# Experts taken by four: gate and up products of two pairs, one block of scatter, turns and gather, then both down products

**Profile.** One profiled execution on the slowest core, in us unless ns is written; L12 is line 12 of the kernel. 1 busy time (PEld: TensorE's weight loads), 2 busy tenths in 40 slices (PEclk: granted clock), 3 DMA queues, 4 the chain that ended last, 5 costly groups with the idle time before them and its releaser, 6 DMA issues.

```text
span 2057.2 us, 21454 instructions
## 1 busy us (share of the span) xinstructions
PE 1996.5 (97%) x8126; PEld 1097.3 (53%) x8126; DVE 897.8 (44%) x1829; ACT 372.1 (18%) x767; POOL 91.4 (4%) x171
## 2 busy tenths in 40 slices
PE   8999999999999999799999999989998999999997
PEld 5556666545766658554443444447765434444442
DVE  3354552345355327856776666661534110111102
ACT  2321000033100010121111111112333111111111
POOL 1021110001111000000000000000001000000000
PEclk9999999999999999999999999999999999999999
DMA  7427885333588751629999999993244999999995
GB/s 266 143 103 270 313 297 206 137 123 123 194 316 299 264 179 67 248 77 418 428 427 427 428 428 427 428 375 119 92 164 164 386 412 427 427 427 427 426 427 224
DMA packets 110993, 593.09 MB, mean 288 GB/s; under 512 B 16823, under 2 KB 21430, under 8 KB 85046
## 3 DMA queue, kind: packets, MB, share of 16 engines
q1 hardware_dynamic: 97846, 541.48, 65.7%
q0 software_dynamic: 13056, 50.33, 6.4%
HBM read 590.74 MB, written 1.05 MB: 288 GB/s over the span
## 4 chain that ended last, share of the span: by engine, by line
PE 89%; DMA 4%; DVE 4%; POOL 1%; issue 1%; ACT 1%; SPq 0%; POOLq 0%; DVEq 0%; ACTq 0%
PE bank L1146 30%; PE bank L802 11%; PE bank L815 11%; PE bank L1029 7%; PE bank L738 6%; PE bank L1130 6%; PE bank L1137 5%; DMA ring<-in_moe_w_up 3%; PE bank L941 3%; PE bank L1049 3%; PE bank L850 1%; PE bank L1263 1%; DMA seventh<-in_moe_w_up 1%; POOL rstd L663 1%; PE bank L1281 1%
## 5 line engine op out<-in xcount | busy, mean ns | idle before, releaser
L1146 PE MATMUL bank<-ring,work 128*64 128x512 f32 x2336 | 636.2, 594 | 5.5 <-DMA ring<-in_moe_w_up 4.4
L1146 PEld LDWEIGHTS bank<-ring,work 128*64 128x64 f32 x2336 | 202.2, 137 | 323.4 <-issue 323.0
L2438 DVE SCALAR_TENSOR_TENSOR work<-work 128x512 f32<-128x512 f32 x384 | 258.6, 745 | 5.1 <-DVE work L2435 4.9
L802 PE MATMUL bank<-hT,ring 128*128 128x256 f32 x1024 | 223.4, 379 | 0.7 <-ACT hT L1421 0.7
L815 PE MATMUL bank<-ring,work 128*128 128x512 f32 x512 | 222.5, 593 | 0.0
L802 PEld LDWEIGHTS bank<-hT,ring 128*128 128x128 f32 x1024 | 194.7, 190 | 32.4 <-issue 6.9
L2442 DVE SCALAR_TENSOR_TENSOR work<-work,bank 128x512 f32<-128x512 f32 x32 | 21.9, 685 | 393.2 <-ACT work L1618 393.2
L2167 DVE SCALAR_TENSOR_TENSOR work<-ring,seventh,work 128x512 f32<-128x512 f32 x168 | 126.3, 752 | 136.5 <-DMA ring<-in_ada_w 131.3
L1146 PE MATMUL bank<-seventh,work 128*64 128x512 f32 x400 | 176.6, 594 | 0.0
L815 PEld LDWEIGHTS bank<-ring,work 128*128 128x128 f32 x512 | 97.3, 190 | 115.4 <-issue 114.7
L1029 PE MATMUL bank<-hT,ring 128*128 128x256 f32 x608 | 137.3, 388 | 0.4 <-ACT hT L1535 0.4
(11 more groups left out here) (391 smaller groups left out, 1664.2 us busy)
## 6 DMA issues: line engine op xcount, KB each, us to landing
ring<-in_moe_w_gate SPq DMA_DIRECT2D x54, 2048.0 KB, 17.3
ring<-in_moe_w_down SPq DMA_DIRECT2D x47, 2048.0 KB, 20.3
ring<-in_moe_w_up SPq DMA_DIRECT2D x45, 2048.0 KB, 20.1
ring<-in_ada_w POOLq DMA_DIRECT2D x48, 1024.0 KB, 9.1
ring<-in_w_up SPq DMA_DIRECT2D x16, 2048.0 KB, 12.9
ring<-in_w_down SPq DMA_DIRECT2D x16, 2048.0 KB, 10.3
ring<-in_w_in SPq DMA_DIRECT2D x10, 2048.0 KB, 8.2
seventh<-in_moe_w_gate SPq DMA_DIRECT2D x10, 2048.0 KB, 20.8
```

Source lines behind the costliest of these rows:

```text
L802: last = pe.matmul(B(4 + b)[:, (c % 2) * S:(c % 2) * S + S], w[:, k, c * P:c * P + P], hT[:, k, :], start=(k == 0), stop=(k == DT - 1))
L1146: last = pe.matmul(b[h, :], x[:, k, h], rows_of(i, j + e, k)[:, c0:c0 + 512], start=(k == 0), stop=(k == kk - 1))
L2438: mo.do(dve.scalar_tensor_tensor(fl(bias[:, h]), mask_b, rbt[:, bass.ds(12 * bk + h, 1)], fl(bias[:, h]), ALU.mult, ALU.add))
```

**Timings so far.**

- runs of the kernel: 2060.52 us median of 3 (2058.84 to 2065.08)
- profiled execution: 2059.16 us, of which its span (first to last instruction) 2057.2 us
- PE busy: 1996.5 us, 97% of the span
- DVE, ACT, POOL busy: 897.8 us (44%), 372.1 us (18%), 91.4 us (4%)
- first expert layer: from 912.8 us (first product) to 1371.3 us (end of the last down)
- second expert layer: from 1590.7 us to 2042.8 us

**Computes.**

```python
# 256 tokens of 1024 columns, 32 experts in 4 groups of 8, hidden width 512, float32
p_group = softmax(xf @ wr_g + br_g); p_top, g_sel = top_k(p_group, 1)
fine = (xf @ wr_e + br_e) of the chosen group
e_val, e_sel = top_k(fine, TOP_E)                      # two experts for each token
gate = p_top * softmax(e_val)
y_rows = (silu(xb @ w_gate[e]) * (xb @ w_up[e])) @ w_down[e]   # for the rows of each expert
out[token] += y_rows * gate
```

**Modification.** The quad is written in another order. PE now does g and u of pair 0, g and u of pair 1, then one block: the scatter of both pairs of the preceding quad, the transposes of both pairs' hidden values, all four gate transposes and the next quad's gather; then d of pair 0 and d of pair 1. The first quad has no scatter at all, and the memsets to zero are gone. In the last quad pair 0 of that quad is scattered between the two downs, and pair 1 at the end. The units of a quad are loaded in the new order (`unit_of`): g, u, g, u, d, d. Both pairs' values live at once, so `aa`, `aTe`, `ye` and `pgT` exist twice; `aTe` takes the places of `th` and `zz`, and the second `ye` and `pgT` lie in `hT` (first layer) or in the finished bias tables (second layer). The down products go into banks U, G, T, X. ACT and DVE follow in the new order.

```diff
-aa = region(4096, 512)
-aTe = region(4608, 512).rearrange("p (k n) -> p k n", k=4)
+aa = [region(4096, 512), region(4608, 512)]
+aTe = [ap.rearrange("p (k n) -> p k n", k=4) for ap in (th, zz)]
 zeros = region(4608, 128)
-ye = region(5120, 1024)
-pgT = region(6144, 256)
+flatT = hT[:, :, :].rearrange("p k s -> p (k s)")
+ye = [[region(5120, 1024), flatT[:, 0:1024]], [region(5120, 1024), work[:, 6144:7168]]]
+pgT = [[region(6144, 256), flatT[:, 1024:1280]], [region(6144, 256), work[:, 7168:7424]]]
...
+def unit_of(j):
+    w = j % 12
+    kind, half = (2, (w - 8) // 2) if w >= 8 else (w // 2 % 2, w // 4)
+    pair = 2 * (j // 12) + half
+    return kind, pair, 2 * pair + j % 2
+
 def unit_used(j, pairs):
-    kind = j % 6 // 2
-    return ("g_filled", "u_filled", "y_filled")[kind], (pairs + j // 6) * (1, 1, 2)[kind] + (2, 2, 4)[kind]
+    kind, pair, _ = unit_of(j)
+    return ("g_filled", "u_filled", "y_filled")[kind], (pairs + pair) * (1, 1, 2)[kind] + (2, 2, 4)[kind]
...
-            own.do(pool.memset(pgT, 0.0))
-            own.do(pool.memset(ye, 0.0))
...
+        def scatter(pairs, ends=None):
+
+            for t in range(TT):
+                for j in pairs:
+                    for hf in range(2):
+                        if ends is not None and t == 0:
+                            pe.wait_ge(m["y_drained"], ends + hf)
+                        last = pe.matmul(B(2 * t + hf), pgT[i][j][:, t * P:t * P + P], ye[i][j][:, 512 * hf:512 * hf + 512],
+                                         start=False, stop=True, skip_group_check=True)
+                        if ends is not None and j == 1:
+                            last.then_inc(m["last_scatter"], 1)
...
+        def down(j, unit, hf):
+            for k in range(4):
+                last = product(((U, G), (T, X))[j][hf], aTe[j], unit, k, 4, 512 * hf)
+            last.then_inc(m["y_filled"], 1)
+
+        def quad(q, it, qd):
+
+            more, pr = qd < QUADS - 1, 2 * it
+            hidden(q, it, qd, 0)
+            hidden(q, it, qd, 1)
+            if qd > 0:
+                pe.wait_ge(m["pg_drained"], it + 1)
+                pe.wait_ge(m["y_drained"], 2 * pr + 2)
+                scatter((0, 1))
+            hidden_turned(pr, 0)
+            hidden_turned(pr, 1)
+            pe.wait_ge(m["pickg_ready"], it + 1)
+            gates_turned(it)
+            if more:
+                pe.wait_ge(m["p_ready"], it + 2 + i)
+                gather(0, U)
                 pe.wait_ge(m["at_drained"], pr + 1)
-                units_landed(unit + 4, q)
-            for k in range(4):
-                last = product((G, U)[hf], aTe, unit + 4, k, 4, 512 * hf)
-            last.then_inc(m["y_filled"], 1)
-
-        def quad(q, it, qd):
-
-            more = qd < QUADS - 1
+                gather(1, T)
+                pe.wait_ge(m["at_drained"], pr + 2)
+                gather(2, X)
+                pe.wait_ge(m["pg_drained"], it + 2)
+                gather(3, G)
             for j in range(2):
-                pr, unit = 2 * it + j, 12 * qd + 6 * j
-                hidden(q, it, qd, j)
-                pe.wait_ge(m["pg_drained"], pr + 1)
-                scatter(0)
-                hidden_turned(pr)
-                scatter(1)
-                if j == 0:
-                    pe.wait_ge(m["pickg_ready"], it + 1)
-                gates_turned(it, j)
-                down(q, pr, unit, 0)
-                if more and j == 1:
-                    pe.wait_ge(m["p_ready"], it + 2 + i)
-                    pe.wait_ge(m["pg_drained"], pr + 2)
-                    gather(0, X)
-                    gather(1, T)
-                    pe.wait_ge(m["xt_drained"], 4 * it + 5)
-                    gather(2, X)
-                    pe.wait_ge(m["xt_drained"], 4 * it + 6)
-                    gather(3, T)
-                down(q, pr, unit, 1)
+                unit = 12 * qd + 8 + 2 * j
+                pe.wait_ge(m["at_drained"], pr + j + 1)
+                units_landed(unit, q)
+                for hf in range(2):
+                    if j == 0 and hf == 1:
+                        pe.wait_ge(m["pg_drained"], it + 2)
+                    if more and j == 0:
+                        pe.wait_ge(m["xt_drained"], 4 * it + (5, 8)[hf])
+                    down(j, unit, hf)
+                if not more and j == 0:
+                    pe.wait_ge(m["y_drained"], 2 * pr + 4)
+                    scatter((0,))
...
-        scatter(0, True, lambda hf: pe.wait_ge(m["y_drained"], 2 * PAIRS * (n + before) + 1 + hf))
-        scatter(1, True)
+            scatter((1,), 2 * PAIRS * (q + before) + 2 * PAIRS + 1)
...
+            pr = 2 * it
+            gate(pr)
+            gate(pr + 1)
+            hidden_turned(pr, 0)
+            hidden_turned(pr, 1)
+            gates_turned(it)
+            if more:
+                for piece, b in enumerate((U, T, X, G)):
+                    gathered(it + 1, piece, b)
             for j in range(2):
-                pr = 2 * it + j
-                gate(pr)
-                hidden_turned(pr)
-                gates_turned(pr)
-                down(pr, 0)
-                if more and j == 1:
-                    for piece, b in enumerate((X, T, X, T)):
-                        gathered(it + 1, piece, b)
-                down(pr, 1)
+                for hf in range(2):
+                    down(pr, j, hf)
...
-            dve.wait_ge(m["pg_filled"], 2 * it + 1)
+            dve.wait_ge(m["pg_filled"], it + 1)
             picks(mo.do, pickg, 4 * qd, True)
             mo.wait()
             dve.sem_inc(m["pickg_ready"], 1)
-            bias_of(4 * qd, 0, 6)
-            gated(2 * it)
-            bias_of(4 * qd, 6, 12)
-            upped(2 * it)
-            bias_of(4 * qd + 1, 0, 12)
+            bias_of(4 * qd, 0, 5)
+            gated(2 * it, 0)
+            bias_of(4 * qd, 5, 12)
+            upped(2 * it, 0)
+            bias_of(4 * qd + 1, 0, 9)
+            gated(2 * it + 1, 1)
+            bias_of(4 * qd + 1, 9, 12)
+            bias_of(4 * qd + 2, 0, 5)
+            upped(2 * it + 1, 1)
             if more:
                 dve.wait_ge(m["gathered"], 4 * it + 4)
                 picks(mo.do, pick, 4 * qd + 4, False)
                 mo.wait()
                 dve.sem_inc(m["p_ready"], 1)
-            bias_of(4 * qd + 2, 0, 12)
-            gated(2 * it + 1)
-            bias_of(4 * qd + 3, 0, 6)
-            upped(2 * it + 1)
-            bias_of(4 * qd + 3, 6, 12)```

PE at the end of the first expert layer, from the last up products on: L1146 is `product` in the kernel before, L1137 the scatter, L1174 and L1168 the transposes of hidden values and of gates.

```order
L1146 MATMUL bank<-ring,work 64x512 x16
L1191 REGISTER_ALU
L1137 MATMUL bank<-work 128x512 x2
L1174 MATMUL bank<-ident,work 128x128 x4
L1137 MATMUL bank<-work 128x512 x2
L1168 MATMUL bank<-ident,work 128x128 x2
```

More of the change, by code:

```diff
@@ L1131, in gather @@
                     last.then_inc(m["gathered"], 1)
-                def scatter(t, ends=False, drained=None):
-                    for hf in range(2):
-                        if drained is not None:
-                            drained(hf)
-                        last = pe.matmul(B(2 * t + hf), pgT[:, t * P:t * P + P], ye[:, 512 * hf:512 * hf + 512], start=False, stop=True,
-                                         skip_group_check=True)
-                        if ends:
-                            last.then_inc(m["last_scatter"], 1)
+                def scatter(pairs, ends=None):
[8 more added lines that the diff above has]
+                                    last.then_inc(m["last_scatter"], 1)
                 def product(b, x, j, k, kk, c0):
@@ L1164, in hidden, with gates_turned @@
                         last.then_inc(m[name], 1)
-                def gates_turned(it, j):
-                    for t in range(TT):
-                        last = pe.transpose(X[:, t * P:t * P + P], pickg[:, t, P * j:P * j + P], ident[:, :])
+                def gates_turned(it):
+                    for j in range(2):
+                        for t in range(TT):
+                            last = pe.transpose(G[:, (2 * j + t) * P:(2 * j + t) * P + P], pickg[:, t, P * j:P * j + P], ident[:, :])
@@ L1169, in gates_turned, with hidden_turned @@
                     last.then_inc(m["pg_filled"], 1)
[L1171 to L1172 removed]
+                def hidden_turned(pr, j):
+                    pe.wait_ge(m["a_ready"], pr + j + 1)
                     for k in range(4):
[L1174 removed]
+                        last = pe.transpose((T, X)[j][:, k * P:k * P + P], aa[j][:, k:k + 4 * P - 3:4], ident[:, :])
@@ L1628, in down, with gates_turned @@
[L1628 to L1642 removed]
+                def gates_turned(it):
+                    act.wait_ge(m["pg_filled"], it + 2)
+                    for j in range(2):
+                        ins = act.activation(pgT[i][j], G[:, 2 * P * j:2 * P * j + 2 * P], ACT.Copy)
+                    ins.then_inc(m["pg_drained"], 1)
```

(7 more changed lines are left out.)

44 lines of the change are left out of this document (19 added, 25 removed).

**Effect.** The kernel needs nearly the same time, 0.47% more.

The changed kernel takes 2071.72 us (median of 4 runs, 2069.18 to 2073.38), the kernel before in the same session 2060.51 (4 runs): ratio 1.0047, 95% interval 1.0031 to 1.0063. It is slower by 11.2 us. Forecast were 2066, from a sum of +6.4. The stated range, 2057 to 2075, holds the time; the forecast's own, 2063 to 2070, doesn't. The profiled execution took 2070.61, its span is 2068.6.

The account below looks back on a forecast made before the run. The weight stream (58.7 us a quad) was taken to bound the expert layers, not PE. From 2059.2, +4.0 in the first layer and +2.4 in the second gave 2065.6, by the median 2066.9; predicted 2066, range 2057 to 2075, its own 2063 to 2070.

Parts of the forecast that it names:

- The stream bounds: Expert layers: weight loads take 58.7 us a quad, PE 57.4 before and 56.9 after, so a faster PE meets an unchanged stream.
- The signs: Expert layers: PE waits for up units in nearly every quad from the second or third, both layers, some 1.8 us each.
- The row behind the last up: End of each expert layer: 34.1 us of PE work after the last up lands; last down 5.7 and 4.2 us later.
- The holes: One gap in the weight stream per expert layer, from a down's slot freed late; closing them gains 1.7 and 1.8 us.
- It just fits: First layer, first quad: the down's slot frees 8.8 us before its unit is due; a lone load takes 7.6 to 10.1.
- So I take both holes as closed: Both layers' stream gaps vanish, leaving +5.7 - 1.7 = +4.0 us in the first and +4.2 - 1.8 = +2.4 in the second.
- the third rival: First layer: the ring of 7 slots starves, first downs' slots free too late; 7 us in all, 2074 us; chance 16%.
- No stretch under 420 GB/s: Sign: no 10 us stretch of the weight stream falls below 420 GB/s between the first reload and the last.
- Between the layers: Time between the two expert layers: loads wait for slots freed at the same time or earlier; change 0.
- PE's own saving: Expert layers: fewer width switches save 0.5 us a quad, giving 56.9; leaving out the zeros saves 3.6 a layer.
- the first quad's wait: First quad of each layer, without scatter cover: PE waits for DVE 1.1 us, or 1.7 where a bias piece stands ahead.
- ACT's wait: Behind the last up, after the first down: PE waits 0.7 us until ACT has copied its second half out.

Follow-up runs that it names:

- half the stream: Odd experts' matrices loaded only as a 64-column strip, PE's work unchanged: kernel before 2057.4 us (ratio 0.9975), changed kernel 2043.2 us (0.9912).
- one product in that wait: Changed kernel with one unused 128x512 product before PE's wait for the second pair's up units, in most quads: 2068.8 us, ratio 1.0037.
- the last kernel: Changed kernel with the preceding quad's scatter between the first pair's gate and up, in every quad but the first: 2060.1 us, ratio 0.9982.

**Why the prediction was right, and where its sizes were off.**

**The stream bounds, so saved PE work is lost.** Right: in the two expert layers, half the stream turns a loss of 9.5 us into a gain of 12.3. The signs came in part: PE waits for an up in seven quads of the first layer, but in the second only in three of the last four, not in nearly every quad. (Two slips change nothing: PE's lead at the last up there is 2012.9 - 2003.8 = 9.1 us by the prediction's numbers, 7.3 only with the hole closed, where it says some 7; and half of 60 with 16 is 46%, with 18 it is 48, where it says 45 and 49.)

**The row behind the last up, +5.7 and +4.2.** Right in kind; as lag it measured 7.3 and 4.2. The missing 1.6 in the first layer is the clock's fall in the last wait, shown by one product in that wait (lag 14.2 in place of 16.0). The prediction gave the waits as 1.8 us each and let them pass as free; they are 1.0 to 2.7, and four of the ten, of 2.11 to 2.71, were followed by the lower clock. The prediction looked at the last up alone. In the changed kernel that is also the landing that holds the end, which was luck: in five of the later kernels it is another one.

**The holes, -1.7 and -1.8.** "It just fits" was worked out for the first quad and held there; the step that failed is "So I take both holes as closed", which let all later quads of the first layer fit too. The old hole closed, but new ones opened, 2.1 us, both behind slow blocks. Without the slow blocks 1.1 us of the stream came back; another 1.0, the difference to the last kernel (434.7 and 433.7), are slots that come free too late even at full clock: the third rival at a seventh of its 7 us. So +0.7 instead of -1.7. In the second layer, with 9 slots, -1.4 came nearly as expected. "No stretch under 420 GB/s" was wrong with it.

**Between the layers, 0.** It took 2.5 longer. What caused it is not settled, but it goes with the clock. Of the ten profiles in which DVE's pieces were not late, it took 218.7 to 220.1 us in six and 221.4 to 221.9 in four, the changed kernel's among these. In the 60 us ahead of the second layer's first product the granted clock was 0.91 in all of the six and 0.86 in all of the four. Kernels of the new order are in both groups; the three of the old order are all in the shorter one. The kernel before, and then the changed one, from 1540 to 1600 us (in the kernel before the last 9 us of it lie in the second layer already):

```profile
1540.00:1600.00 60.00, 53.00 (x244) 33.69 (x244) 26.74 (x98) 16.12 (x31) 5.20 (x11) 0.91 0.40 146
```

```profile
1540.00:1600.00 60.00, 53.22 (x218) 36.02 (x217) 26.26 (x97) 14.66 (x28) 4.06 (x9) 0.86 0.40 156
```

**PE's own saving, the first quad's wait and ACT's.** A quad takes 56.7 (forecast 56.9) and ACT's wait 0.7, as forecast; the first quad's wait was 1.0 in the first layer and 0.2 in the second, where 1.7 and 1.1 stood.

**Sum.** In the profiles -0.5 + 7.9 + 2.5 + 1.6 is +11.4 by the spans (rounded terms), against +6.4: +2.4 of the miss from the stream and +1.6 from the clock in the first layer, +2.5 from between the layers, -0.8 in the second layer, of which 1.3 came before its tenth landing; the rest, -0.7, lies ahead of the first expert product and of the eighth landing. So the direction and the row behind the last up were right for the reason given, but the sum missed almost half of what was measured. The range held by luck: it was left wide for the third rival, which gave only about 1 of the 5 us that were missing.

**What to carry to other kernels.**

Where a stream of loads sets the pace, an order of work is judged by one number for each landing: the engine's work still behind it, less the time that the stream still needs. The largest of them is how far the end lies behind the last landing, and work that needs no load belongs where it raises none of the others. Mending one place only passes the end to the next largest, which may lie a quad earlier; and an engine that waits for its loads is not idle for nothing if its clock falls in the wait.

**What the runs showed of the hardware.**

- TensorE's clock fell to 1.2 GHz behind single waits of 2.1 to 2.8 us for a DMA in a row that was busy otherwise, in 10 of 14 cases, and the next block took 8.5 to 8.8 us instead of 7.09 (granted clock over it 0.81 to 0.83).
- The time before the first expert product, the same work in all kernels, has two values some 5 us apart. The granted clock in 840 to 905 us goes with it: 0.89 and 0.88 in the kernel before and the changed one (first product at 912.8 and 912.2), 0.82 in the kernel before with half the stream and in the last kernel (917.8 and 916.6). The runs of the kernel before spread accordingly, 2058.4 to 2065.6. What decides it stays open.
- The time between the two expert layers also has two values, 218.7 to 220.1 and 221.4 to 221.9 us, with a granted clock of 0.91 and 0.86 in the 60 us ahead of the second layer.
